# LayerNorm statistics by channel sums on VectorE, with one product each, in the ConvGLU stages

**Profiler page.** The page is one execution under the profiler, slowest core; times in us unless marked ns, Lnnn a source line. Parts: engine busy times, 40 slices in busy tenths (PEclk is TensorE's granted clock), DMA queues, the critical chain, the costliest instruction groups (busy, mean ns, idle before and its releaser), DMA issues.

```text
span 1567.6 us, 25805 instructions; the slowest of 8 cores (1566.7 to 1567.6 us)
## 1 busy us (share of the span) xinstructions
PE 1474.1 (94%) x9834; PEld 960.7 (61%) x9834; DVE 904.8 (58%) x1603; ACT 791.5 (50%) x1368; POOL 174.2 (11%) x303
## 2 busy tenths in 40 slices
PE   4999977789999999999999999999999999999996
PEld 2443754456666666666666666666666666666666
DVE  3304446567765238666228857866776425877646
ACT  1222467667773047775026515526787215676335
POOL 2000004211110011111000010010111001111000
PEclk9999988889999999999999999999999999999998
DMA  9304325164444434444444443443444545576423
GB/s 136 45 14 81 96 76 142 28 96 81 68 72 69 75 59 74 70 80 73 74 70 68 68 73 63 68 69 60 75 76 74 83 74 78 88 130 114 86 37 73
DMA packets 78982, 118.90 MB, mean 76 GB/s; under 512 B 5520, under 2 KB 43152, under 8 KB 78864
## 3 DMA queue, kind: packets, MB, share of 16 engines
q0 software_dynamic: 58592, 95.60, 39.2%
q1 hardware_dynamic: 20272, 21.67, 5.4%
HBM read 200.21 MB, written 8.39 MB: 133 GB/s over the span
## 4 chain that ended last, share of the span: by engine, by line
PE 83%; DVE 8%; ACT 4%; issue 2%; DMA 2%; POOL 0%; DVEq 0%; ACTq 0%; POOLq 0%
PE ps L425 60%; PE ps L630 15%; PE ps L652 3%; PE ps L540 2%; DMA hb<-xT 2%; DVE hr L1022 2%; DVE zz L1006 2%; PE ps L480 1%; DVE hr L1025 1%; DVE cb L1303 1%; ACT arena L814 1%; DVE arena L1313 1%; PE ps L514 1%; ACT zz L720 1%; DVE cb L1306 1%
## 5 line engine op out<-in xcount | busy, mean ns | idle before, releaser
L425 PE MATMUL ps<-hb,ringA 128*128 128x344 bf16 (+9 forms) x5952 | 935.7, 321 | 31.6 <-DMA hb<-xT 19.8
L425 PEld LDWEIGHTS ps<-hb,ringA 128*128 128x128 bf16 x5952 | 589.7, 99 | 373.5 <-issue 109.8
L630 PE MATMUL ps<-arena,ringB 128*128 128x344 bf16 (+5 forms) x1584 | 230.2, 307 | 0.0
L866 ACT ACTIVATE gb<-ps,PT 128x344 bf16<-128x344 f32 (+5 forms) x264 | 144.3, 547 | 157.4 <-PE ps L425 143.9
L738 ACT ACTIVATE hb<-hr,PT 128x344 bf16<-128x344 f32 (+6 forms) x144 | 96.1, 668 | 223.9 <-DVE hr L1025 223.9
L630 PEld LDWEIGHTS ps<-arena,ringB 128*128 128x128 bf16 x1584 | 153.4, 97 | 76.3
L1359 POOL DMA_DIRECT2D ringA<-wA x130 | 92.9, 715 | 799.9 <-PE ps L425 632.0
L720 ACT ACTIVATE zz<-hr,DT 128x344 bf16<-128x344 f32 (+11 forms) x152 | 79.5, 559 | 127.0 <-DVE hr L1215 50.4
L1254 DVE SCALAR_TENSOR_TENSOR hr<-hr,DT,ps 128x344 f32<-128x344 f32 (+5 forms) x72 | 41.0, 569 | 176.6 <-PE ps L630 176.6
L1241 DVE SCALAR_TENSOR_TENSOR cb<-gb,PT,cb 128x1017 f32<-128x1017 bf16 (+3 forms) x60 | 77.2, 1287 | 106.5 <-ACT cb L869 106.5
L869 ACT ACTIVATE cb<-ps,DT,PT 128x330 f32<-128x330 f32 (+3 forms) x180 | 113.5, 631 | 0.0
(11 more groups left out here) (122 smaller groups left out, 1256.3 us busy)
## 6 DMA issues: line engine op xcount, KB each, us to landing
ringA<-wA POOLq DMA_DIRECT2D x130, 512.0 KB, 5.9
ringB<-wB POOLq DMA_DIRECT2D x27, 704.0 KB, 7.8
hb<-xT POOLq DMA_DIRECT2D x6, 688.0 KB, 35.3
hr<-xT SPq DMA_DIRECT2D x2, 2064.0 KB, 11.9
hr<-xT SPq DMA_DIRECT2D x3, 1376.0 KB, 16.4
outT<-hr SPq DMA_DIRECT2D x2, 1376.0 KB, 8.0
hb<-wB POOLq DMA_DIRECT2D x10, 256.0 KB, 8.3
hr<-hr SPq DMA_DIRECT2D x64, 32.2 KB, 2.6
```

The lines of the kernel that those rows point to most:

```text
L425: mm = pe.matmul(ps[b][:, 0:n], lhs(k), rhs(k), start=(k == 0), stop=(k == nk - 1))
L630: mm = pe.matmul(ps[bk][:, 0:b - a], w2[:, k, :], hid[:, k, a - lo:b - lo], start=(k == 0), stop=(k == NFC - 1))
L866: act.activation(out=gb[:, a - lo + 1:b - lo + 1], in_=ps[x][:, 0:n], func=AF.Identity, bias=pcol("ffn_b_up", l * 44 + j), scale=1.0) \
```

**Starting point.**

- median of 3 runs: 1573.4 us (1571.49 to 1622.73)
- profiled execution: 1569.29 us
- its span, slowest core: 1567.6 us
- TensorE busy: 1474.1 us (94%)
- VectorE busy: 904.8 us (58%)
- ScalarE busy: 791.5 us (50%)
- GpSimd busy: 174.2 us (11%)
- TensorE's share of the chain that ended last: 83%
- statistics products of the 8-chunk LayerNorms: 400 matmuls, 64.3 us busy

**Task.**

```python
def layer_norm(x, g, b):
    mu = jnp.mean(x32, axis=-1, keepdims=True)
    var = jnp.mean(jnp.square(x32 - mu), axis=-1, keepdims=True)
    y = (x32 - mu) * lax.rsqrt(var + LN_EPS) * g + b

def conv_glu(x, w_up, b_up, conv_w, conv_b, w_down, b_down):
    h = x @ w_up + b_up                                   # 1024 -> 2 * 2816
    g, v = jnp.split(h, 2, axis=-1)
    g = dwconv(g, conv_w, conv_b)                         # width 3
    return (jax.nn.silu(g) * v) @ w_down + b_down

for i in range(2):
    h = layer_norm(ALPHA * h + mixer(h), mix_ln_g[i], mix_ln_b[i])
    h = layer_norm(ALPHA * h + conv_glu(h, ...), ffn_ln_g[i], ffn_ln_b[i])
```

**Change tried.** It acts on four of the eight half-stage LayerNorms, those that run in the background of a ConvGLU half (12 tiles of 3 each). For them VectorE adds the 8 chunks of `hr` in fp32 (4 pairs, 2 pairs, 1 pair, the summed bias in the last step) into one bf16 tile; ScalarE writes the squares in fp32 into the buffer that held casts and squares, in two portions of 4, and VectorE adds them in the same way. TensorE then makes one matmul for the mean and one for the mean square. The 8 casts of these tiles are gone. The chain of these stages has four steps ahead of the first statistics where it had one, and the squares and sums of the next tile are put at other steps. Some bias sums are made once in the setup.

```diff
+SUMMED = ((0, 1), (1, 0), (2, 1), (3, 0))
+    zsum = sb("zsum", [128, 2, TW], BF16)
+    zsq = zz[...].bitcast(F32).rearrange("p (c w) -> p c w", c=NCH)
+        it.summed = (i, t) in [(i, 3 * h + x) for i, h in SUMMED for x in range(3)]
 # TensorE
         def ln_stats(it):
+            if it.summed:
+                pe.wait_ge(*at("zsum", it.key, "m"))
+                pe.matmul(ps[it.bm][:, 0:n], it.ones[:, :], zsum[:, 0, 0:n], start=True, stop=True)...
+                pe.wait_ge(*at("zsum", it.key, "q"))
+                pe.matmul(ps[it.be][:, 0:n], it.ones[:, :], zsum[:, 1, 0:n], start=True, stop=True)...
+                return
         def ln_chain(items, lead=0):
-            for _ in range(lead + 1):
+            for _ in range(4 if items[0].summed else lead + 1):
                 yield
 # ScalarE
         def square(it, c):
+            if it.summed:
+                if c == 4:
+                    act.wait_ge(*at("zsum", it.key, "m"))
+                act.activation(out=zsq[:, c, 0:it.n], in_=it.src(c), func=AF.Square, bias=it.add(c)) ...
+                return
         def ln_chain(items, lead=0):
+            if items[0].summed:
+                yield
+                for c in range(4):
+                    square(items[0], c)
+                yield
+                for c in range(4, 8):
+                    square(items[0], c)
+                yield
+                yield
...
-                        for c in range(2 * k, min(2 * k + 2, it.nch)):
+                        k2 = k if not it.summed or k < 2 else k - 2 if k in (4, 5) else 4
+                        for c in range(2 * k2, min(2 * k2 + 2, it.nch)):
                             square(items[q + 1], c)
 # VectorE
+        def channel_sums(it, part):
+            n = it.n
+            if part == "m":
+                dve.tensor_tensor(out=zsq[:, 4:8, 0:n], in0=hr[:, 0:4, it.a:it.b], in1=hr[:, 4:8, it.a:it.b], op=ALU.add)
+                dve.tensor_tensor(out=zsq[:, 4:6, 0:n], in0=zsq[:, 4:6, 0:n], in1=zsq[:, 6:8, 0:n], op=ALU.add)
+                dve.scalar_tensor_tensor(out=zsum[:, 0, 0:n], in0=zsq[:, 4, 0:n], scalar=dcol("ccs", 7 * it.i),
+                                         in1=zsq[:, 5, 0:n], op0=ALU.add, op1=ALU.add)
+            else:
+                dve.wait_ge(*at("sq", it.key, 7))
+                dve.tensor_tensor(out=zsq[:, 0:4, 0:n], in0=zsq[:, 0:4, 0:n], in1=zsq[:, 4:8, 0:n], op=ALU.add)
+                dve.tensor_tensor(out=zsq[:, 0:2, 0:n], in0=zsq[:, 0:2, 0:n], in1=zsq[:, 2:4, 0:n], op=ALU.add)
+                dve.tensor_tensor(out=zsum[:, 1, 0:n], in0=zsq[:, 0, 0:n], in1=zsq[:, 1, 0:n], op=ALU.add)
         def ln_chain(items, lead=0):
+            if items[0].summed:
+                yield
+                channel_sums(items[0], "m")
+                yield
+                yield
+                channel_sums(items[0], "q")
+                yield
...
                     ln_step(it, k)
-                    if q + 1 < len(items):
+                    if q + 1 < len(items) and it.summed:
+                        if k in (2, 7):
+                            channel_sums(items[q + 1], "m" if k == 2 else "q")
+                    elif q + 1 < len(items):
                         for c in range(2 * k, min(2 * k + 2, it.nch)):
                             cast(items[q + 1], c)
```

More of the change, by code:

```diff
@@ L66 @@
 DCOL = {"hbg": 0, "hbv": 4, "ag": 8, "cc": 8 + 32, "eps": 8 + 64, "w1b": 8 + 65}
-NDCOL = 8 + 65 + 44
+DCOL["ccs"] = 8 + 65 + 44
+NDCOL = 8 + 65 + 44 + 4 * 7
 GA_M0IN, GA_M0OUT, GA_F0UP, GA_M1IN, GA_M1OUT, GA_F1UP = 0, 6, 10, 32, 44, 48
@@ L308, in dcol @@
         return DT[:, c:c + 1]
+    zsq = zz[:, :, :, :].rearrange("p a c w -> p (a c w)").bitcast(F32).rearrange("p (c w) -> p c w", c=NCH)
     a_order = [GA_M0IN + 5, GA_M0IN, GA_M0IN + 1, GA_M0IN + 2, GA_M0IN + 3, GA_M0IN + 4]
@@ L351, in __init__ @@
             self.i = 0
+            self.summed = False
         def add(self, c):
@@ L434, in ln_stats @@
             n = it.n
+            if it.summed:
+                pe.wait_ge(*at("zsum", it.key, "m"))
+                pe.wait_ge(*claim(it.bm, ("ln", it.key, "A", it.nch - 1)))
+                pe.matmul(ps[it.bm][:, 0:n], it.ones[:, :], zsum[:, 0, 0:n], start=True, stop=True).then_inc(*done("stat", it.key, "m"))
+                pe.wait_ge(*at("zsum", it.key, "q"))
+                pe.wait_ge(*claim(it.be, ("ln", it.key, "B", it.nch - 1)))
+                pe.matmul(ps[it.be][:, 0:n], it.ones[:, :], zsum[:, 1, 0:n], start=True, stop=True).then_inc(*done("stat", it.key, "e"))
+                return
             pe.wait_ge(*at("sq", it.key, it.nch - 1))
@@ L719, in square @@
         def square(it, c):
+            if it.summed:
+                if c == 4:
+                    act.wait_ge(*at("zsum", it.key, "m"))
+                act.activation(out=zsq[:, c, 0:it.n], in_=it.src(c), func=AF.Square, bias=it.add(c)) \
+                    .wait_op(*at(*ln_source(it, c)), "sem-ge").then_inc(*done("sq", it.key, c))
+                return
             act.activation(out=it.zq[:, c, 0:it.n], in_=it.src(c), func=AF.Square, bias=0.0 if it.add(c) is None else it.add(c)) \
@@ L747, in ln_chain @@
         def ln_chain(items, lead=0):
-            for c in range(items[0].nch):
-                square(items[0], c)
-            for _ in range(lead + 1):
+            if items[0].summed:
                 yield
+                for c in range(4):
[6 more added lines that the diff above has]
+            else:
+                for c in range(items[0].nch):
+                    square(items[0], c)
+                for _ in range(lead + 1):
+                    yield
             for q, it in enumerate(items):
@@ L991, in setup @@
                 dve.scalar_tensor_tensor(out=DT[:, d1:d1 + 8], in0=PT[:, b0:b0 + 8], scalar=ALPHA, in1=PT[:, n0:n0 + 8],
-                                         op0=ALU.mult, op1=ALU.add)
+                                         op0=ALU.mult, op1=ALU.add).then_inc(*done("cc", i))
+            for i in range(4):
+                d0, s0 = DCOL["ccs"] + 7 * i, PCOL["b_out_ab"] if i == 0 else DCOL["cc"] + 8 * i - 8
+                t = PT if i == 0 else DT
+                if i == 0:
+                    d = dve.tensor_tensor(out=DT[:, d0 + 3:d0 + 7], in0=t[:, s0:s0 + 4], in1=t[:, s0 + 4:s0 + 8], op=ALU.add)
+                else:
+                    dve.wait_ge(*at("cc", i - 1))
+                    d = dve.tensor_tensor(out=DT[:, d0 + 3:d0 + 7], in0=t[:, s0:s0 + 4], in1=t[:, s0 + 4:s0 + 8], op=ALU.add)
+                d.then_inc(*done("ccs", i, 4))
+                dve.wait_ge(*at("ccs", i, 4))
+                dve.tensor_tensor(out=DT[:, d0 + 1:d0 + 3], in0=DT[:, d0 + 3:d0 + 5], in1=DT[:, d0 + 5:d0 + 7], op=ALU.add).then_inc(*done("ccs", i, 2))
+                dve.wait_ge(*at("ccs", i, 2))
+                dve.tensor_tensor(out=DT[:, d0:d0 + 1], in0=DT[:, d0 + 1:d0 + 2], in1=DT[:, d0 + 2:d0 + 3], op=ALU.add).then_inc(*done("ccs", i, 1))
             for l in range(2):
@@ L1007, in cast @@
                 .then_inc(*done("zb", it.key, c))
+        def channel_sums(it, part):
+            n = it.n
+            if part == "m":
+                dve.wait_ge(*at(*ln_source(it, 7)))
+                dve.tensor_tensor(out=zsq[:, 4:8, 0:n], in0=hr[:, 0:4, it.a:it.b], in1=hr[:, 4:8, it.a:it.b], op=ALU.add) \
+                    .then_inc(*done("zadd", it.key, "m", 4))
+                dve.wait_ge(*at("zadd", it.key, "m", 4))
+                dve.tensor_tensor(out=zsq[:, 4:6, 0:n], in0=zsq[:, 4:6, 0:n], in1=zsq[:, 6:8, 0:n], op=ALU.add).then_inc(*done("zadd", it.key, "m", 2))
+                dve.wait_ge(*at("zadd", it.key, "m", 2))
+                dve.scalar_tensor_tensor(out=zsum[:, 0, 0:n], in0=zsq[:, 4, 0:n], scalar=dcol("ccs", 7 * it.i), in1=zsq[:, 5, 0:n],
+                                         op0=ALU.add, op1=ALU.add).then_inc(*done("zsum", it.key, "m"))
+            else:
+                dve.wait_ge(*at("sq", it.key, 7))
+                dve.tensor_tensor(out=zsq[:, 0:4, 0:n], in0=zsq[:, 0:4, 0:n], in1=zsq[:, 4:8, 0:n], op=ALU.add).then_inc(*done("zadd", it.key, "q", 4))
+                dve.wait_ge(*at("zadd", it.key, "q", 4))
+                dve.tensor_tensor(out=zsq[:, 0:2, 0:n], in0=zsq[:, 0:2, 0:n], in1=zsq[:, 2:4, 0:n], op=ALU.add).then_inc(*done("zadd", it.key, "q", 2))
+                dve.wait_ge(*at("zadd", it.key, "q", 2))
+                dve.tensor_tensor(out=zsum[:, 1, 0:n], in0=zsq[:, 0, 0:n], in1=zsq[:, 1, 0:n], op=ALU.add).then_inc(*done("zsum", it.key, "q"))
         def ln_sub(it):
@@ L1034, in ln_chain @@
         def ln_chain(items, lead=0):
-            for c in range(items[0].nch):
-                cast(items[0], c)
-            for _ in range(lead + 1):
+            if items[0].summed:
                 yield
+                channel_sums(items[0], "m")
[3 more added lines that the diff above has]
+                yield
+            else:
+                for c in range(items[0].nch):
```

(3 more changed lines are left out.)

**Estimate beforehand.** TensorE was taken to set the pace in the ConvGLU halves; 24.4 + 6.7 - 5 - 4 = 22 us gained, so 1551 us was predicted, range 1543 to 1565.

**After the run.** Faster: a run takes 1.0% less time than it did.

The changed kernel takes 1555.9 us (median of 4 runs, 1555.19 to 1556.41), the kernel before 1572.45 us in the same comparison; the ratio is 0.9899, 95% interval 0.988 to 0.9919. It is 16.5 us faster, clear of noise and within 2%. The profiled execution of the changed kernel took 1556.41 us.

What follows compares the result with a forecast made beforehand.

Steps and rivals of the forecast that it cites:

- 168 statistics products: ConvGLU halves: each of 12 tiles drops from 16 to 2 matmuls on TensorE, each saving 0.145 us; 24.4 us gained.
- these 6.7 us go too: Start of three of four halves: waits through VectorE's first-tile casts, 2.2 us each, vanish with four steps of lead.
- The three drained steps: Last three chain steps run after the down projection, delaying `hb`: 3 us at the short convolution, about 1 at two gate projections.
- VectorE's sums: Sums cost VectorE 2.6 us more per tile than casts, 31 us in all; 4 us of waits put on TensorE.
- 9 us of new waits: Costs given back in the forecast sum: 5 us for the drained steps and 4 us for waits on VectorE's sums.

**Why the prediction was right, and which of its terms were not.**

The forecast was 1551 us, with 1543 to 1565 as range and no change over 2%; the time was 1555.9 us, 16.5 us less than before where 22 were forecast. Direction, class and range held. That the change stays within 2% says little, as 2% are 31 us; the forecast is judged by its terms.

*The cause.* TensorE sets the pace in the ConvGLU halves (148.7 of 150 us busy before), and 168 statistics products at 0.145 us each, 24.4 us, were taken from it. This is the main cause of the measured gain, and it was shown: with the sums and steps kept and only the products made eight times again, the kernel took 1575.6 us, as much as before the change (ratio 0.9993), and the 20.6 us that came back in the middle of the eight cores' spans are the 24.4 less 4.0 us, by which TensorE's wait for VectorE had become shorter. By the Trainium skill, TensorE: Matmul & The Clock Gate, section "Back-to-back issue gap", an isolated gap between matmuls of N columns at full clock is N / 2.4 + 2.5 ns, by estimate 146 ns for 344, and a stream of weight loads and matmuls runs faster than that at large N (131 ns at 512). The trace, which is such a stream, has 1029 matmuls in 148.67 us, 144.5 ns: it stands at the formula and does not show the faster stream.

*The waits at the start of the halves.* TensorE waited at the start of the ConvGLU halves for the casts and squares of the LayerNorm's first tile. The forecast counted three of 2.2 us, 6.7 in all, as gained, since the statistics now come four steps in. There were four, and the one it overlooked was the longest, 7.5 us in the first half: 14.1 us. But they weren't gained as waits. With only the four-step lead added to the kernel before, other waits for ScalarE came 16 and 24 matmuls into the half (7.5 us became 2.4 and 3.3, and 2.1 us became 0.7 and 3.2) and the kernel was no faster, 1578.9 us (ratio 1.0013, interval 0.9957 to 1.007); only in the third half did the wait, 2.4 us, go outright. The step that failed is "these 6.7 us go too": a wait was counted as removed because the instruction that waited was moved, without asking for what the next instruction would wait.

*The three drained steps.* The LayerNorm's chain grew from 40 to 43 steps while a half has room for 40, so the last three are done late. They were forecast at 5 us and cost 4.5 (TensorE waits 0.7, 3.1 and 0.7 us for the third tile of the LayerNorm's result, `hb`): with one empty step taken out per tile, 40 in all, exactly these waits went. A further 2.4 us for `hb` at the start of the first half comes from a chain that the change doesn't touch; it shows as soon as the 7.5 us wait ahead of it is moved, with the lead alone too.

*VectorE's sums.* Forecast: 31 us more work and 4 us of waits. The work grew by 40.4 us, because the casts that went were cheaper than priced: eight of them take 2.56 us in a row, not 8 x 0.40, and the sums dearer: from its first instruction to the next work one takes 3.1 to 3.2 us, not 2.9, twice a tile. (The forecast's own 1.3 ns an element for 4 + 2 + 1 chunks of 344 gives 3.1 us; the 2.9 was a slip.) By the Trainium skill, VectorE: DVE Perf Modes, section "The perf-mode tier table", `tensor_scalar` on fp32 in SBUF runs in a 2x mode and `tensor_tensor` in 1x. The trace agrees by what a further element costs: a cast took 388 ns for 330 elements and 395 for 344, 0.5 ns each, an addition 0.88 us for 688 and 1.58 for 1376, 1.0 ns each. The waits were sized too small by about three times: 8.8 us for the first tile's second sum, since TensorE came to it 2.0 to 2.4 us early in each half and not just in time, and 3.6 us more in mid-half for the banks that hold the values, which VectorE's products free, less 1.1 us saved there at the ends of the up projections. With that sum issued one step earlier the 8.8 us went and 6.2 us appeared at value banks, so it is VectorE's lateness in the first groups of a half that costs, and the place of the sum decides how much of it TensorE sees.

*What was not in it.* TensorE waits 4.1 us for ScalarE's evictions of the first gate products, which stand behind its first four squares.

The account on core 1: TensorE's waits in the four halves and at the start of the short convolution add up to 20.8 us before and 29.3 after, so 8.5 us were given back; 24.4 - 8.5 = 15.9, measured 16.2. That the two are so near is in part luck, as several terms that are not in it cancel: the program's start was 1.7 us shorter and its end 1.3 longer, both outside the changed stages, and behind the waits that went the statistics products ran 3.9 us faster (16 in 4.74 and 4.19 us before, 2.5 at the full clock), while in the short convolution they ran 2.6 us slower than before. On the slowest cores of the two profiled executions the gain was 12.7 us (1567.6 to 1554.9). The forecast had 9 us of new waits against 6.7 removed, a net cost of 2.3 us, and it was 8.5: that is the 6 us by which it was too good. The 24.4 us held, and every other term but the drained steps was too good; the range, up to 1565 us, had room for that.

**What to carry to other kernels.**

Work taken from an engine that is 99% busy was gained here at its own duration (with the products put back 20.6 of their 24.4 us came back, and the rest filled a wait); a wait whose instruction is only moved is not gained until one has looked for what the instructions behind it will wait. Where background work is spread by counting output tiles of the foreground, a long piece has a place in the foreground's period: choose the number of steps so that it doesn't fall between two results that free banks, and count again whenever a step is added or removed (one empty step fewer per tile cost 9 us here). Adding chunks before a product by a matrix of ones moves reduction from TensorE to VectorE at 6.3 against 2.6 us of VectorE per tile for 2.0 us of TensorE; here VectorE had that time on average, 71 to 85 us busy of 150, but not at every place, and 11.3 us of TensorE's waits were the price.

**What the runs showed of the hardware.**

A short wait was followed by the lower clock on some cores and not on others. Windows behind the waits for the first tile's second sum in the first two halves, on the slowest core of the changed kernel (core 6) and then on core 1, with the columns of the earlier trace rows:

```profile
343.00:350.00 7.00, 6.51 (x34) 4.01 (x35) 4.67 (x7) 1.02 (x2) 0.71 (x1) 0.76 0.45 82
...
581.00:590.00 9.00, 8.72 (x49) 5.36 (x50) 4.48 (x7) 3.09 (x5) 0.91 (x2) 0.81 0.31 49
```

```profile
341.00:348.00 7.00, 7.00 (x49) 4.75 (x50) 4.03 (x6) 3.11 (x5) 0.71 (x1) 1.00 0.50 88
577.00:586.00 9.00, 8.93 (x62) 6.04 (x63) 4.17 (x6) 4.93 (x9) 0.91 (x2) 1.00 0.36 58
```

The second of these windows on core 0:

```profile
577.00:586.00 9.00, 9.00 (x52) 5.54 (x50) 3.56 (x6) 3.89 (x6) 0.91 (x2) 0.81 0.26 41
```

The column behind POOL's is the granted clock. After waits of 2.21 and 2.07 us core 6 had a mean of 0.76 and 0.81 (part of the stretch at 1.2 GHz, the rest at 2.4), core 1 after 2.30 and 2.08 us had the full clock. In the second half every core has this wait with 2.06 to 2.08 us, and the window behind it shows 0.81 on cores 0 and 4, 0.87 on core 5 and 1.00 on cores 1, 2, 3 and 7; what decides between them was not found. By core 6's timeline pieces of 33 and 48 matmuls there took 6.52 and 8.86 us; at 0.145 us each they would take 4.8 and 7.0, some 3.5 us less. The starts of the stages agree: core 6 is 2.6 us behind core 1 when the first half begins (321.98 for 319.43), 4.2 when the second begins (561.51 for 557.29) and 5.9 at the short convolution (805.75 for 799.86), so the two stretches cost it 3.3 us. They are not simply the 3.5 us between the two spans (1554.9 and 1551.4), as the 2.6 us were lost before and the end behind the last product was 2.9 us shorter on core 6. But less 3.3 us core 6 would have had 1551.6 us and core 7, with 1552.3, would have been the slowest. The kernel before had the like behind its 7.5 us wait, where the window from 328 to 334 us has the clock at 0.50 on core 1, and the changed one 1.00.

VectorE's fp32 addition of four chunks at once, 1376 elements, took 1.58 us, 1.15 ns an element, against 0.52 us and 1.5 ns for a single chunk of 344. By the Trainium skill, VectorE: DVE Perf Modes, section "The TRN2 errata — SBUF-src ops pay a fixed extra latency per instruction", an fp32 `tensor_tensor` takes (N + 151) / 0.96 ns, by estimate 1.59 and 0.52 us for these two; the trace agrees, with 1.58 and 0.52.
